# Attention inputs loaded in turn 16 of the scan, into the place of h's second part

**Trace summary.** The page is one execution under the profiler, slowest core; times in us unless marked ns, Lnnn a source line. Parts: engine busy times, 40 slices in busy tenths (PEclk is TensorE's granted clock), DMA queues, the critical chain, the costliest instruction groups (busy, mean ns, idle before and its releaser), DMA issues. The chain is left out here.

```text
span 1423.1 us, 39039 instructions; the slowest of 8 cores (1395.7 to 1423.1 us)
## 1 busy us (share of the span) xinstructions
PE 1245.2 (87%) x17185; PEld 1092.8 (77%) x17185; DVE 742.6 (52%) x1686; ACT 498.0 (35%) x1056; POOL 321.8 (23%) x295
## 2 busy tenths in 40 slices
PE   3699999989999999999999999675548795999997
PEld 0588999977888888888888877544426695999996
DVE  0564544446655545554555446534448555656554
ACT  1763531123332323333332333221117524534432
POOL 2000001043354334343443423210004010000001
PEclk8699999999999999999999999996658797999998
DMA  8463132122222122121221325350174425565550
GB/s 277 142 174 104 59 112 71 47 63 66 66 78 63 46 60 75 48 76 46 76 64 53 94 76 172 100 141 14 20 229 138 124 92 135 164 164 164 162 160 34
DMA packets 178665, 144.00 MB, mean 101 GB/s; under 512 B 14032, under 2 KB 160808, under 8 KB 177472
## 3 DMA queue, kind: packets, MB, share of 16 engines
q1 hardware_dynamic: 134908, 109.36, 26.5%
q10 hardware_dynamic: 43588, 32.14, 7.7%
HBM read 119.14 MB, written 22.35 MB: 99 GB/s over the span
## 5 line engine op out<-in xcount | busy, mean ns | idle before, releaser
L766 PE MATMUL wkv_front<-h_hi_late,w_hi 128*128 128x400 f32 (+1 forms) x328 | 118.1, 360 | 0.0
L766 PE MATMUL wkv_front<-h_lo_late,w_hi 128*128 128x400 f32 (+1 forms) x328 | 109.3, 333 | 0.0
L766 PE MATMUL wkv_front<-h_hi_late,w_lo 128*128 128x400 f32 (+1 forms) x328 | 109.1, 333 | 0.0
L743 POOL TENSOR_TENSOR w_lo<-w_raw,w_hi 128x1024 fp32r<-128x1024 f32 x33 | 78.6, 2380 | 131.8 <-ACT w_hi L738 131.8
L2327 DVE TENSOR_TENSOR ff_lo<-ff_raw,ff_hi 128x1024 fp32r<-128x1024 f32 x64 | 78.5, 1226 | 40.6 <-ACT ff_hi L2276 40.6
L2037 PE MATMUL ff_ps<-h_hi,ff_hi 128*128 128x288 f32 x256 | 78.0, 305 | 12.7 <-DVE h_lo L2343 12.6
L2276 ACT ACTIVATE ff_hi<-ff_raw 128x1024 fp32r<-128x1024 f32 x64 | 67.4, 1053 | 54.4 <-PE ff_ps L2037 48.9
L2037 PE MATMUL proj_ps<-h_hi_late,h_hi_early 128*128 128x400 f32 (+1 forms) x216 | 78.3, 363 | 0.0
L2037 PE MATMUL proj_ps<-h_lo_late,h_hi_early 128*128 128x400 f32 (+1 forms) x216 | 77.9, 361 | 0.0
L2037 PE MATMUL proj_ps<-h_hi_late,h_lo_early 128*128 128x400 f32 (+1 forms) x216 | 77.7, 360 | 0.0
L2037 PE MATMUL ff_ps<-hidden_hi,ff_hi 128*128 128x288 f32 x256 | 76.5, 299 | 0.6 <-DVE ff_lo L2327 0.6
(11 more groups left out here) (350 smaller groups left out, 3318.6 us busy)
## 6 DMA issues: line engine op xcount, KB each, us to landing
ff_raw<-in_w_ff SPq DMA_DIRECT2D x64, 512.0 KB, 4.2
w_raw<-in_w_in ACTq DMA_DIRECT2D x30, 512.0 KB, 4.5
w_raw<-in_w_ada SPq DMA_DIRECT2D x22, 512.0 KB, 4.9
ada_w<-in_w_ada SPq DMA_DIRECT2D x8, 1024.0 KB, 14.9
x_rows<-in_x_window SPq DMA_DIRECT2D x16, 512.0 KB, 4.9
rows_mixed<-keep_proj SPq DMA_DIRECT2D x14, 576.0 KB, 5.5
w_raw<-in_w_in SPq DMA_DIRECT2D x12, 512.0 KB, 6.9
proj_mixed<-in_w_ada SPq DMA_DIRECT2D x10, 512.0 KB, 5.5
```

The source lines that it names most:

```text
L743: pool.tensor_tensor(self.lo[:, n % 2], self.raw[:, n % 2], self.hi[:, n % 2].bitcast(F32), ALU.subtract).then_inc(self.lo_made, 1)
L766: mm = pe.matmul(self.bank(g)[:, 0:w], weights[:, n % 2, kk, :], h[:, kk, :], start=(kk == 0 and j == 0), stop=last)
```

**Timings so far.**

| | us |
|---|---|
| time, median of 3 runs | 1420.56 (1413.88 to 1474.32) |
| profiled execution, its own time | 1424.86 |
| its span, slowest core (3) | 1423.1 |
| spans of the cores | 1395.7 to 1423.1 |
| core 3: load of vT (1600 KB) from issue to landing | 11.4 |
| core 3: kT (1600 KB), qT (576 KB) | 16.9, 21.2 |
| core 3: cache k and v (512 KB each) | 19.7, 17.2 |
| core 3: bias rows, 8 loads of 128 KB (median) | 10.9 |
| core 3: PE busy in 1028 to 1040, 1040 to 1051, 1051 to 1066 | 0.46, 6.00, 6.68 |

**Task.**

```python
h = modulate(x, P["norm_mix_g"][l], sh1, sc1)
proj = h @ P["w_in"][l]
p_r, q, k, v, gates = jnp.split(proj, [R_PROJ, R_PROJ + D_A, R_PROJ + 2 * D_A, R_PROJ + 3 * D_A], axis=-1)
y_r, s_new, last_row = rwkv7_branch(p_r, ...)
y_a = attend(q, k, v, P["rel_table"][l]).reshape(B, T, D_A)
gate_r, gate_a = jnp.split(jax.nn.sigmoid(gates), 2, axis=-1)
merged = gate_r * (y_r @ P["w_br_r"][l]) + gate_a * (y_a @ P["w_br_a"][l])
x = x + g1 * (merged @ P["w_out"][l])
h2 = modulate(x, P["norm_mlp_g"][l], sh2, sc2)
x = x + g2 * (jnp.square(jax.nn.relu(h2 @ P["w_ff1"][l])) @ P["w_ff2"][l])

def band_attend(q, k, v, bias, valid):
    s = jnp.einsum("bqhd,bkhd->bhqk", q, k).astype(jnp.float32) * ATT_SCALE + bias
    s = jnp.where(valid, s, jnp.finfo(jnp.float32).min)
    p = jax.nn.softmax(s, axis=-1).astype(v.dtype)
    return jnp.einsum("bhqk,bkhd->bqhd", p, v)
```

**Change tried.** A new class, made before the scan, places the attention's inputs and the merge's raw weight buffer at fixed offsets from the end of a core's own tiles up to where the scan's room begins, which is where h's second part lies. SyncE issues the loads in the scan's block, behind the last loads of turn 16, once the last projection block beside the scan has been taken and stored. The eight bias loads go from ScalarE's queue to SyncE's. The later stages take fixed offsets as well; their operations stay as they were.

```diff
+OWN_END = 27936
+WEIGHTS_AT = EARLY_AT
+MERGE_AT = WEIGHTS_AT + 2 * 8 * D * 4
+class Ahead:
+    def __init__(self, nc, k):
+        self.k, self.stack = k, ExitStack()
+        room = Map(nc, OWN_END)
...
+        self.vT, self.kT, self.qT = room.take("vT", [P, NP, NKEY]), room.take("kT", [P, NP, NKEY]), room.take("qT", [P, NP, NO])
+        self.ck, self.cv = room.take("cache_k_rows", [P, PAST // P, DR]), room.take("cache_v_rows", [P, PAST // P, DR])
+        self.inputs_end = room.next
+        self.raw = room.take("merge_w_raw", [P, 2, D])
+        self.rev = self.raw[:, :, :].rearrange("p b n -> p (b n)").rearrange("p (h n) -> p h n", h=NH)
+        self.pair = room.take("merged_pair", [P, 2, NO])
+        assert room.next <= EARLY_AT
...
+    def load(self, sp, beside):
+        k = self.k
+        sp.wait_ge(beside.taken, len(beside.blocks))
+        for j in range(2):
+            sp.wait_ge(beside.stored[j], 16 * len([g for g in range(beside.nmixed, len(beside.blocks)) if g % 2 == j]))
+        rows = k.proj.rearrange("(r p) t -> p r t", p=P)
+        sp.dma_start(self.vT[:, :, :], rows[:, VT:VT + NP, KEY0:NT]).then_inc(self.v_loaded, 16)
+        for h in range(NH):
+            sp.dma_start(self.rev[:, h, :], bass.AP(tensor=k.ext.tensor, offset=h * EXT, ap=[[1, P], [1, self.rev.shape[2]]])).then_inc(self.back[h], 16)
+        sp.dma_start(self.kT[:, :, :], rows[:, KT_:KT_ + NP, KEY0:NT]).then_inc(self.qk_loaded, 16)
+        sp.dma_start(self.qT[:, :, :], rows[:, QT:QT + NP, OWN0:NT]).then_inc(self.qk_loaded, 16)
+        sp.dma_start(self.ck[:, :, :], k.cache_k.rearrange("(c p) h d -> p c (h d)", p=P)).then_inc(self.cache_loaded, 16)
+        sp.dma_start(self.cv[:, :, :], k.cache_v.rearrange("(c p) h d -> p c (h d)", p=P)).then_inc(self.cache_loaded, 16)
@@ build_rwkv
+    k.ahead = Ahead(nc, k)
...
                         if beside.block(*at) is not None:
                             beside.load_ada(sp, beside.block(*at) + 1)
+                k.ahead.load(sp, beside)
                 w.store_state(sp, LAST - 1, k.p_wkv, k.p_shift)
                 store(sp, LAST - 1)
@@ build_attention_inputs
             @block.sync
             def _(sp):
-                sp.dma_start(vT[:, :, :], rows[:, VT:VT + NP, KEY0:NT]).then_inc(v_loaded, 16)
                 sp.dma_start(mod_rows[:, :], k.mod_rows.rearrange("g (t p) -> (g t) p", p=P)).then_inc(mod_loaded, 16)
-                sp.dma_start(a.kT[:, :, :], rows[:, KT_:KT_ + NP, KEY0:NT]).then_inc(qk_loaded, 16)
-                sp.dma_start(a.qT[:, :, :], rows[:, QT:QT + NP, OWN0:NT]).then_inc(qk_loaded, 16)
-                sp.dma_start(ck[:, :, :], k.cache_k.rearrange("(c p) h d -> p c (h d)", p=P)).then_inc(cache_loaded, 16)
-                sp.dma_start(a.cv[:, :, :], k.cache_v.rearrange("(c p) h d -> p c (h d)", p=P)).then_inc(cache_loaded, 16)
                 sp.wait_ge(kept, NKT + 1)
...
             @block.scalar
             def _(act):
-                for h in range(NH):
-                    act.dma_start(rev[:, h, :], bass.AP(tensor=k.ext.tensor, offset=h * EXT, ap=[[1, P], [1, NEAR]])).then_inc(back[h], 16)
                 act.dma_start(srev[:, :, :], bass.AP(tensor=k.ext.tensor, offset=96, ap=[[1, DEC], [EXT, NH], [1, SKEYS]])).then_inc(sback, 16)
@@ MergeWeights
-        self.raw = ctx.enter_context(nc.sbuf_tensor("merge_w_raw", [P, self.NRAW, D], F32))
-        self.hi, self.lo = (ctx.enter_context(nc.sbuf_tensor(n, [P, 8, D], F32R)) for n in ("branch_w_hi", "branch_w_lo"))
+        self.raw = k.ahead.raw
+        self.hi, self.lo = (room.take(n, [P, 8, D], F32R) for n in ("branch_w_hi", "branch_w_lo"))
```

More of the change, by code:

```diff
@@ L181, in take, with sem @@
         return t
+OWN_END = 27936
[5 more added lines that the diff above has]
+        room = Map(nc, OWN_END)
+        def sem(name):
+            return self.stack.enter_context(nc.semaphore(name))
+        self.vT, self.kT, self.qT = room.take("vT", [P, NP, NKEY]), room.take("kT", [P, NP, NKEY]), room.take("qT", [P, NP, NO])
[5 more added lines that the diff above has]
+        assert room.next <= EARLY_AT
+        self.v_loaded, self.qk_loaded, self.cache_loaded = sem("v_loaded"), sem("qk_loaded"), sem("cache_loaded")
+        self.back = [sem(f"bias_loaded{i}") for i in range(NH)]
+    def load(self, sp, beside):
[11 more added lines that the diff above has]
+        sp.dma_start(self.cv[:, :, :], k.cache_v.rearrange("(c p) h d -> p c (h d)", p=P)).then_inc(self.cache_loaded, 16)
 class Modulation:
@@ L1701, in build_attention @@
     with ExitStack() as ctx:
+        room = Map(nc, MERGE_AT)
         def sb(name, shape):
-            return ctx.enter_context(nc.sbuf_tensor(name, shape, F32))
+            return room.take(name, shape)
         a = Tensors()
-        a.qT, a.kT = sb("qT", [P, NP, NO]), sb("kT", [P, NP, NKEY])
+        a.qT, a.kT, a.cv = k.ahead.qT, k.ahead.kT, k.ahead.cv
         a.V = sb("v_rows", [P, NKT + 1, DR])
@@ L1708, in build_attention @@
         a.sbias = sb("sample_bias", [DEC, NH, SKEYS])
-        a.ckT, a.cv = sb("cache_kT", [P, NP, PAST]), sb("cache_v_rows", [P, PAST // P, DR])
+        a.ckT = sb("cache_kT", [P, NP, PAST])
+        a.room = room
         build_attention_inputs(nc, k, a, mw)
@@ L1722, in build_attention_inputs @@
     with ExitStack() as ctx:
[L1723 to L1726, removed]
+        ahead, room = k.ahead, Map(nc, WEIGHTS_AT)
+        ctx.callback(ahead.stack.close)
+        vT, ck, rev, back = ahead.vT, ahead.ck, ahead.rev, ahead.back
+        cache_loaded, qk_loaded, v_loaded = ahead.cache_loaded, ahead.qk_loaded, ahead.v_loaded
+        krow = room.take("k_rows", [P, len(kept_tiles), DR])
         pv = [ctx.enter_context(nc.psum_tensor(f"v_ps{i}", [P, 512], F32)) for i in range(2)]
         pk = [ctx.enter_context(nc.psum_tensor(f"k_ps{i}", [P, 512], F32)) for i in range(2)]
-        qk_loaded = ctx.enter_context(nc.semaphore("qk_loaded"))
-        v_loaded = ctx.enter_context(nc.semaphore("v_loaded"))
         turned = ctx.enter_context(nc.semaphore("v_turned"))
@@ L1736, in build_attention_inputs @@
         v_stored = ctx.enter_context(nc.semaphore("v_stored"))
-        rev = mw.raw[:, :, :].rearrange("p b n -> p (b n)").rearrange("p (h n) -> p h n", n=NEAR)
-        srev = ctx.enter_context(nc.sbuf_tensor("sample_bias_backwards", [DEC, NH, SKEYS], F32))
-        back = [ctx.enter_context(nc.semaphore(f"bias_loaded{i}")) for i in range(NH)]
+        assert rev.shape[2] == NEAR
+        srev = room.take("sample_bias_backwards", [DEC, NH, SKEYS])
         sback = ctx.enter_context(nc.semaphore("sample_bias_loaded"))
         bias_turned = ctx.enter_context(nc.semaphore("bias_turned"))
-        hidden = ctx.enter_context(nc.sbuf_tensor("hidden_tiles", [P, NTILE], F32))
+        hidden = room.take("hidden_tiles", [P, NTILE])
         NMOD = 4 * KD
-        mod_rows = ctx.enter_context(nc.sbuf_tensor("mod_rows_kept", [2 * NMOD, P], F32))
+        mod_rows = room.take("mod_rows_kept", [2 * NMOD, P])
         pm = ctx.enter_context(nc.psum_tensor("mod_columns_ps", [P, 2, NMOD], F32))
@@ L1747, in build_attention_inputs @@
         mod_made = ctx.enter_context(nc.semaphore("mod_columns_made"))
-        rows = k.proj.rearrange("(r p) t -> p r t", p=P)
         def size(j):
@@ L1849, in __init__ @@
         self.k, self.a = k, a
+        low, rest = Map(nc, OWN_END), a.room
         def sb(name, shape):
-            return ctx.enter_context(nc.sbuf_tensor(name, shape, F32))
+            return (rest if name in ("scores", "probs_turned") else low).take(name, shape)
         def sem(name):
@@ L1860, in __init__ @@
         self.idle = sb("idle", [P, 2])
+        assert low.next <= OWN_END + NP * NKEY * 4
         self.ps_s = [ctx.enter_context(nc.psum_tensor(f"scores_ps{j}", [P, 1024], F32)) for j in range(2)]
@@ L2049, in __init__ @@
     def __init__(self, ctx, nc, k):
-        self.raw = ctx.enter_context(nc.sbuf_tensor("merge_w_raw", [P, self.NRAW, D], F32))
-        self.hi, self.lo = (ctx.enter_context(nc.sbuf_tensor(n, [P, 8, D], F32R)) for n in ("branch_w_hi", "branch_w_lo"))
+        room = Map(nc, WEIGHTS_AT)
+        self.raw = k.ahead.raw
+        self.hi, self.lo = (room.take(n, [P, 8, D], F32R) for n in ("branch_w_hi", "branch_w_lo"))
+        assert room.next == MERGE_AT
         self.y, self.y_loaded = k.x_own, ctx.enter_context(nc.semaphore("y_r_loaded"))
@@ L2075, in build_merge @@
     with ExitStack() as ctx:
-        def sb(name, shape, dt=F32):
-            return ctx.enter_context(nc.sbuf_tensor(name, shape, dt))
+        low, rest = Map(nc, OWN_END + NO * 4), Map(nc, MERGE_AT)
         def sem(name):
@@ L2081, in build_merge @@
         wraw, whi_s, wlo_s = mw.raw, mw.hi_s, mw.lo_s
[L2082 to L2086, removed]
+        out_hi, out_lo = (rest.take(n, [P, KD, D], F32R) for n in ("out_w_hi", "out_w_lo"))
+        yhi, ylo, mhi, mlo = (low.take(n, [P, KD, NO], F32R) for n in ("y_hi", "y_lo", "merged_hi", "merged_lo"))
```

(6 more changed lines are left out.)

**Forecast.** Between scan and scores, waits for loads would go, leaving a chain of transposes and VectorE work: 6.5, 6.75, 7.6 and 0.4 us to start, 21.2 us. 37.5 - 21.2 = 16.3; 1420.6 - 16.3 = 1404.3 us; predicted 1404, between 1394 and 1416.

**After the run.** Faster: a run takes 1.4% less time than it did.

| | before | after |
|---|---|---|
| time, median | 1419.31 us (4 runs) | 1396.69 us (4 runs, 1393.88 to 1400.70) |
| ratio | 1 | 0.9855 (95% interval 0.9813 to 0.9898) |
| ratio, measured again on another chip | 1 (1414.28 us) | 0.9867 (0.9848 to 0.9887; 1393.94 us) |
| spans of the cores, profiled execution | 1395.7 to 1423.1 | 1377.1 to 1392.1 |
| mean span of the eight cores | 1408.3 | 1385.0 |

What follows compares the result with a forecast made beforehand.

Steps and rivals of the forecast that it cites:

- the attention's loads came off the path: Between scan end and the attention's first scores: loads issued near 958, 70 us before use; 37.5 us becomes 21.2, gain 16.3.
- its two waits for DMA: On core 3, TensorE's idle before the transposes of v, 15.82 us, and then until qT landed, 5.26 us; both would go.
- The three pieces: Work left before the scores: transposes of v 6.5 us; of k, cache and modulation 6.75; VectorE's last modulation and bias 7.6.
- all of the gain in the attention's stage: The change acts only between scan end and the attention's first scores; work unchanged, only its wait goes, 16.3 us.
- 16.3 us less in the stage are 16.3 us less time: The stage's 16.3 us gain comes on every core alike, ahead of stages that don't change, so time falls by 16.3 us.
- The forecast risk: Early transfers hold up the scan's last turns (stores, output rows, instruction fetches); with 25 us added, time near 1429 us.
- the 41 us estimated: Time the 5.8 MB of early loads need in SyncE's queue, at the rate of vT (1.6 MB in 11.4 us).

**Why the prediction was right, and what it missed.**

**The main cause was forecast: the attention's loads came off the path.** The prediction said that the stage of the attention's inputs would shrink from 37.5 to 21.2 us on the slowest core, because its two waits for DMA would go and its work stay. On the slowest core after the change it took 20.4 us; over eight cores the stage fell from 36.2 to 20.7 us, 15.5 us where 16.3 were forecast. The three pieces it added up (transposes of v, transposes of k and the cache, VectorE's last bias) ran one after the other as said. With the same layout and the loads issued where they had been, the stage took 36.6 us and the time was that of before (ratio 0.9991, 0.9970 to 1.0012): the early issue does it, not the fixed places.

**The first step that failed: all of the gain in the attention's stage.** The prediction took turn 16 of the scan to stay as it was, and named the queue there only as a risk. In fact the loads pushed a 7 KB store (p_shift) away from the last two strips of w_ada, for which TensorE waits in that turn. On one core the wait for them fell from 12.9 to 2.9 us; the stretch of the turn that holds it (from VectorE's first wkv_RH, a step of the scan, to its next) fell from 19.1 to 13.8 us over the cores. With only this store put back directly behind the strips, and the loads still early, the stretch took 19.4 us and the ratio was 0.9929 (0.9912 to 0.9946), against 0.9867 (0.9848 to 0.9887) for the change as it is. So of about 19 us the early loads alone bring about 10 (0.0071 of 1414 us), and the store's place about 9 more (0.0062 of 1414 us; 5 to 12 by the intervals).

**The second step that failed: 16.3 us less in the stage are 16.3 us less time.** With the store in its old place the stage still shrank by 15.2 us, but the time fell by 10. The spans of the runs show where part of it is lost: the mean of the eight cores went from 1404.0 us (19 runs before, on the same chip) to 1391.3 us (6 runs), 12.7 us less, and the slowest core, which sets the time, lay 11.0 us over the mean where it had lain 8.5. For the change as it is, the mean went from 1403.2 to 1383.2 us and the distance from 10.2 to 9.5 us. Why the cores spread more in the first case isn't settled. That the wait for the strips was uneven there, 15.2 to 26.5 us, doesn't explain it by itself: in the kernel before it was nearly as uneven, 15.5 to 24.0 us.

**The forecast risk came only in small.** The prediction feared that 5.8 MB in the queue would delay the scan by up to 25 us. The strips ahead of the loads did land later than with nothing behind them: the stretch of turn 16 took 13.8 us with the loads, 10.9 us in the kernel before without the store. From the end of that stretch to the next block the scan took 53.0 to 53.7 us in three executions with early loads, and 50.9 to 54.7 us in three without them (the kernel before, the new layout alone, the store left out); a delay of 2 or 3 us there can't be told from their spread, one of 25 us can be ruled out. The transfers were quicker than the 41 us estimated: on one core the last of them landed 26 us after the first was issued, and between 941 and 950 us it moved 305 GB/s.

**The store alone is worth little without the early loads.** In the kernel before, leaving it out cut the stretch from 19.1 to 10.9 us but the time only by a ratio of 0.9969 (0.9943 to 0.9995), with the inputs at 38.3 us; issued 21 to 23 us behind the strips it cut the stretch to 11.2 us and the time not at all (0.9991, 0.9976 to 1.0007), as the last turn grew: 30.7 us from the keeping of the state to its first wkv_RH, 26.9 before and 26.4 without the store. The turn's output, which was issued behind the store, landed after 8.8 to 20.8 us instead of 2.5 to 6.2; what the turn itself waited for longer was not settled.

**The number was in part luck.** The time, 1396.69 us, lies 7 us below the 1404 us forecast and inside the range of 1394 to 1416, near its lower end. Two misses of opposite sign make it up: the early loads alone brought about 10 us of the 16.3 forecast, and the store's place, of which the prediction says nothing, about 9. Besides, the prediction started from 1420.6 us, the median of three runs; of the four runs now on record, without the one of 1474.32 us, the median is 1418.06 us.

**What to carry to other kernels.**

Loads that only wait for room can take their whole wait out of a stage if a dead buffer can hold them; how much of that reaches the time is another matter (here 10 of 15 us), and the mean span of the cores beside the slowest one's, over many runs, shows how much of a gain is lost to their spread. Before moving issues in a queue, list what stands just behind the transfers that compute waits for: a store of few bytes in thousands of pieces belongs behind everything that is waited for, and ahead of nothing urgent.

**What was not expected of the hardware.**

A store of 7 KB held up a transfer that was issued before it. The load of 512 KB issued just ahead of it landed after 15.5 us; with 5.8 MB of loads behind it instead after 4.7 us, and with nothing behind it after 3.9 us, on the same core and at the same place of the scan. The slowest such load of each core took 8.0 to 15.8 us with the store behind, 5.4 to 6.7 us with the loads and 5.0 to 6.3 us with nothing. The rates of core 1 in 40 slices of 941 to 950 us; the kernel before:

```profile
GB/s 382 346 310 218 146 36 0 9 0 0 18 0 9 9 0 9 0 36 46 82 27 27 18 18 36 64 55 9 18 18 82 46 9 64 18 36 18 64 18 36
```

and without the store:

```profile
GB/s 255 391 391 282 264 118 64 73 91 155 191 209 309 382 400 337 146 55 27 0 0 0 0 0 0 0 0 0 0 0 0 0 0 0 0 0 0 0 0 0
```

With the store behind it the load creeps at some tens of GB/s from 942 us on; without it the load is over by about 945 us. It isn't that other bytes filled the path, as the rate itself is low; but the DMA engines weren't idle either. In these 9 us the 264 packets of SyncE's queue took 57.4% of the 16 engines' time, 0.31 us each; without the store 477 packets took 28.9%, 0.09 us each. The store's own packets aren't there yet in this time (18 packets under 512 bytes), they fall after 950 us. DMA view of the kernel before, core 1, 950 to 957 us:

```profile
DMA packets 1981, 0.33 MB, mean 47 GB/s; under 512 B 1824, under 2 KB 1824, under 8 KB 1981
```

The Trainium skill, page "DMA: Bandwidth & Descriptors", section "Rules for kernel authors", says of a last dimension that isn't contiguous that it becomes one descriptor per element. The trace agrees: the store's 128 x 14 elements are 1792, and 1824 packets were under 512 bytes. Why the packets of the load ahead take longer while the store stands behind it, no run here shows.
